# Rotary queries projected by tokens and then transposed, in a hybrid pooling and attention layer on eight cores

## The chip, the cores and the metric

The kernel runs on the 8 cores of one Trainium2 chip. Each core computes one batch element of 2048 tokens, and the cores exchange nothing. The metric is the device time of the slowest core, in microseconds (us). Matrix multiplications and matrix transposes run on TensorE (PE in the profile), elementwise work on VectorE (DVE), ScalarE (ACT) and GpSimd (POOL). SyncE (SP) issues most DMAs.

## The reference

One layer with two token mixers that read the same normalised input, a shared output projection, a residual and a final norm. The part that matters is mixer B, attention with a compressed query and key, and in it the rotary part of the query:

```python
q = (rmsnorm(c_q, q_norm_g) @ w_q_b).reshape(B, L, N_HEADS, QK_NOPE + QK_ROPE)   # 4 heads, 128 + 64
q_nope = q[..., :QK_NOPE]
q_rope = apply_rope(q[..., QK_NOPE:], cos[:, None, :], sin[:, None, :])
k_rope = apply_rope(k_r, cos, sin)                                               # one key for all heads
# apply_rope: x1, x2 = halves of 32; [x1 * cos - x2 * sin, x1 * sin + x2 * cos]
s = (einsum(q_nope, k_nope) + einsum(q_rope, k_rope)) * scale                    # block-causal, chunks of 64
```

The rest is: `h + concat(silu(gate) * pool_mixer, silu(gate) * attention) @ w_out`, where the pool mixer takes means over trailing windows of 2, 4, 8 and 16 tokens. 16 meta tokens stand in front of the sequence.

## The kernel before

The 2048 tokens are 16 tiles of 128 (tile 0 is the 16 meta tokens), taken two by two as 8 groups, p = 0 to 7. The program is one list of events, `plan`, that `schedule()` builds, and every engine walks through this list in order and does its own part of each event. So the order of the list is the order on each engine. The list begins with the names in `EARLY`, written out by hand, for groups 0 and 1 and for the latent work of groups 2 and 3. Then comes one stage for each of the groups 2 to 7. A stage holds the attention steps of its group (`sc`, a score block, and `pv`, the product with the values) and between them, at shares of the stage given by tables, the pooling of the same group (`POOLING`), the output projection of the group before (`PROJECT`) and the latent work of the group two ahead (`LATENT`). Stages 6 and 7 have no latent work.

The events that matter here, with the line of their matrix work and of what takes it out of PSUM:

- `sq`, `xs`, `xtr`, `lat`, `cn`, `ctr`: for one token tile, sum of squares (ACT, L683), scaling (DVE, L823), transpose to `xnT` (PE L441 for tiles 0 to 6, a DMA from tile 7, L1157), the latent projection (PE L456), its norm and the rotated key (DVE L848 to L861), and the transpose of the result to `cqT` and `keys` (PE L464, ACT L710 and L715).
- `qa`: the non-rotary queries of two heads (PE L485, ACT L727).
- `qr`: the rotary queries of two heads for all 256 tokens of a group, (p, hp) with hp = 0, 1. PE does four matmuls of 128x256 (L496): two for the projection and two for the projection with the halves of 64 swapped. DVE multiplies the 128x512 result by a table of cosines and sines (L879, into `tcs`) and adds the two halves, one add of 64x256 for each head (L884, into `qr`). The other 64 rows of each head in `qr` stay zero, set once by POOL.
- `v` (PE L507): `v p 0` and `v p 1` go to ACT (L721), `v p 2` to DVE (L892, `Vedge`).
- `win`, `mean`, `pm`: window sums and means on DVE (L906 to L930), then `pm` on PE (L542), which waits for `mean p 1` in its second half, `pm p 1`.
- `ga`, `pg`, `pi`: gate and pooling projections (PE L514, L532).
- `ot`: transpose of the attention output to `aoT`, two DMAs on SP (L1165), or PE for the last group. `op p i hf` (PE L567, DVE adds to `y`, L977) needs `wo`, `aoT` and `poT`.
- `load5`, in POOL's part of the list behind `lat8`, issues the half of `wo` that `op 0 0 0` needs first.

What ties the engines together is a ring of PSUM banks: each event that writes a bank on PE (all above but `sc` and `pv`) takes the next bank of the ring, and waits first until the bank's last contents have been taken out. Before the first score the ring has 8 banks, after it 3 (`NB`). So from then on such an event waits for the DVE or ACT part of the third one ahead of it.

`HOT` puts matmuls of zeros (L425) ahead of some early events. The functions that the diff touches:

Of the kernel before, what the change touches and what calls it, by code (L numbers as in the profile page):

```python
# [6 lines left out]
F32 = mybir.dt.float32  # L7
# [5 lines left out]
NMETA = 16  # L13
# [13 lines left out]
def attention_steps(p):  # L27
# [5 lines left out]
ON_PE = ("gb", "xtr", "lat", "ctr", "wa", "qa", "qr", "v", "ga", "pim", "pi", "pg", "pm", "ot", "op", "lot", "lop")  # L33
XT_DMA = 7
AHEAD = 2
# [5 lines left out]
    "qr0": 0.92, "qr1": 0.94}  # L41
# [33 lines left out]
def latents(p):  # L75
# [56 lines left out]
def schedule():  # L132
# [37 lines left out]
    for k in ("sq", "xs", "xtr", "lat", "cn", "ctr", "qr", "win", "mean", "pm", "ssq", "fin", "op", "sc", "pv", "ao"):  # L170
# [4 lines left out]
    for p in range(NP):  # L175
# [16 lines left out]
def build_nc(S):  # L192
# [17 lines left out]
    wqr_d = din("w_qr", (128, 2, 2, 2, 128))  # L210
# [6 lines left out]
    rot_d = din("rot_t", (128, NP, 768))  # L217
# [39 lines left out]
    with ExitStack() as es:  # L257
# [26 lines left out]
        wqr = sb("wqr", (128, 2, 2, 2, 128), BF16)  # L284
# [61 lines left out]
        d_aoT = [sem("d_aoT%d" % i) for i in range(2)]  # L346
        (d_grow, d_ident, d_psc, d_gfin, d_rotm, d_wlat, d_wlat2, d_wag, d_wpi, d_wpg, d_wo, d_wqT, d_wkT, d_wqr,
# [26 lines left out]
        def key_place(t):  # L374
# [420 lines left out]
        def dve(e):  # L795
# [9 lines left out]
            for ev in plan:  # L805
# [20 lines left out]
                elif kind == "cn":  # L826
# [426 lines left out]
```

## Time and profile before

| | us |
|---|---|
| median of 3 runs | 342.22 |
| lowest and highest | 341.86, 343.98 |
| span of the profiled execution, slowest core (core 1) | 341.8 |
| spans of the 8 cores in it | 335.2 to 341.8 |

| engine | busy us | share of the span | instructions |
|---|---|---|---|
| PE | 316.7 | 93% | 2378 |
| DVE | 206.0 | 60% | 448 |
| ACT | 210.3 | 62% | 446 |
| POOL | 62.8 | 18% | 129 |

The page is that of core 1. HBM was read for 33.70 MB and written for 8.39 MB. A matmul's "mean ns of one" is from its start to its end, and matmuls overlap in the array, so what a matmul costs PE is the distance from one start to the next in the timeline. "Idle before" is the time an engine stood still right before a group, with what ended it. The granted clock is 1.00 where TensorE ran at 2.4 GHz and 0.50 where it ran at 1.2 GHz.

### The profile page before, as it was taken

The page shows a single profiled execution, that of the slowest core. Times are in us where ns is not written, and L with a number is a line of the kernel's source. Part 1 is how long each engine was busy: PE and PEld are TensorE (multiplying, and loading weights), DVE is VectorE, ACT ScalarE, POOL GpSimd, SP SyncE. Part 2 cuts the span into 40 slices and gives each one's busy share as a digit, 9 for nine tenths or more (in the row PEclk, how much of TensorE's full clock was granted, in tenths as well). Part 3 has the DMA queues.
Part 4 walks back from the last instruction along what each step waited for, and adds up shares of the span by engine and source line. Part 5 has one row for each costly group of instructions (what it writes and reads, how often), then busy time and mean ns, then how long its engine had stood idle before and what let it go on. Part 6 is the DMA issues. An engine that isn't in the chain of part 4 may idle for free.

```text
span 341.8 us, 8055 instructions; the slowest of 8 cores (335.2 to 341.8 us)
## 1 busy us (share of the span) xinstructions
PE 316.7 (93%) x2378; PEld 200.4 (59%) x2378; DVE 206.0 (60%) x448; ACT 210.3 (62%) x446; POOL 62.8 (18%) x129
## 2 busy tenths in 40 slices
PE   4997699979499999999999999999999999999990
PEld 2345356847355855776577556856677656865650
DVE  1327823798459588767875687355673566046635
ACT  2656884777425775577557757566657557675624
POOL 5535840126002121003000210020000000000002
PEclk9999999999879999999999999999999999999996
DMA  7996999799915945363345032410035002500113
GB/s 135 197 236 139 190 207 207 160 193 230 171 58 169 240 117 153 123 204 31 94 150 144 1 96 76 144 61 3 0 125 153 3 3 77 140 0 2 52 74 123
DMA packets 29227, 39.99 MB, mean 117 GB/s; under 512 B 19553, under 2 KB 20081, under 8 KB 29186
## 3 DMA queue, kind: packets, MB, share of 16 engines
q1 hardware_dynamic: 26594, 31.87, 34.6%
q0 software_dynamic: 2448, 7.08, 13.5%
q10 hardware_dynamic: 144, 0.52, 0.5%
q8 instruction: 21, 0.34, 0.4%
q14 instruction: 20, 0.16, 0.2%
HBM read 33.70 MB, written 8.39 MB: 123 GB/s over the span
## 4 chain that ended last, share of the span: by engine, by line
PE 79%; DMA 8%; issue 3%; ACT 3%; POOL 3%; DVE 2%; DVEq 0%; ACTq 0%; SPq 0%; POOLq 0%
PE bank L625 17%; PE bank L567 15%; PE bank L532 15%; PE bank L645 8%; PE bank L514 8%; PE bank L456 5%; DMA wo<-w_o 4%; DMA xt<-x 3%; PE bank L485 2%; PE bank L496 2%; PE bank L590 2%; DMA xt<-meta 1%; PE bank L507 1%; PE bank L542 1%; PE bank L464 1%
## 5 line engine op out<-in xcount | busy, mean ns | idle before, releaser
L763 ACT ACTIVATE pTb<-bank 128x512 bf16<-128x512 f32 x128 | 75.0, 598 | 31.9 <-PE bank L625 29.0
L625 PE MATMUL bank<-qr,keys 128*128 128x512 bf16 (+1 forms) x160 | 54.6, 357 | 0.0
L625 PE MATMUL bank<-qa,keys 128*128 128x512 bf16 (+1 forms) x160 | 54.5, 357 | 0.0
L645 PEld LDWEIGHTS bank<-Vaug,pTb 128*128 128x128 bf16 x512 | 38.6, 98 | 21.3 <-issue 0.2
L645 PE MATMUL bank<-Vaug,pTb 128*128 128x129 bf16 x512 | 48.2, 220 | 0.0
L1037 POOL TENSOR_SCALAR stat<-stat 128x1 f32<-128x1 f32 (+1 forms) x31 | 7.5, 242 | 210.5 <-DVE junk L1015 157.9
L977 DVE TENSOR_TENSOR y<-bank,y 128x512 f32<-128x512 f32 x28 | 19.3, 689 | 26.2 <-PE bank L567 26.2
L567 PE MATMUL bank<-wo,poT 128*128 128x512 bf16 x112 | 30.5, 396 | 4.3 <-DMA wo<-w_o 4.3
L823 DVE SCALAR_TENSOR_TENSOR xs<-xt,stat,gin 128x1024 bf16<-128x1024 f32 (+1 forms) x17 | 21.6, 1279 | 16.6 <-POOL stat L1040 16.5
L514 PE MATMUL bank<-wag,xnT 128*128 128x512 bf16 x128 | 30.2, 379 | 0.0
L532 PE MATMUL bank<-xnT,wpi 128*128 128x256 bf16 x256 | 29.9, 273 | 0.0
L567 PE MATMUL bank<-wo,aoT 128*128 128x512 bf16 x112 | 29.8, 390 | 0.0
L532 PE MATMUL bank<-xnT,wpg 128*128 128x256 bf16 x256 | 29.6, 273 | 0.0
L532 PEld LDWEIGHTS bank<-xnT,wpi 128*128 128x128 bf16 x256 | 25.0, 98 | 5.0
L532 PEld LDWEIGHTS bank<-xnT,wpg 128*128 128x128 bf16 x256 | 25.0, 98 | 4.5
L456 PE MATMUL bank<-wlat,xnT 128*128 128x448 bf16 x128 | 26.2, 352 | 0.5 <-ACT xnT L689 0.5
L753 ACT ACTIVATE sgp<-bank 128x512 f32<-128x512 f32 x16 | 9.6, 597 | 26.1 <-PE bank L532 26.1
L906 DVE TENSOR_TENSOR ta<-pin 128x1084 f32<-128x1084 f32 x8 | 10.3, 1286 | 22.3 <-ACT pin L744 22.3
L1023 DVE SCALAR_TENSOR_TENSOR y<-y,stat,gfin 128x1024 f32<-128x1024 f32 x14 | 17.9, 1280 | 7.5 <-POOL stat L1040 7.5
L962 DVE SCALAR_TENSOR_TENSOR ao<-bank,rden,sga 128x128 bf16<-128x128 f32 x64 | 19.5, 346 | 3.4
L939 DVE SCALAR_TENSOR_TENSOR poT<-bank,psc,sgp 128x256 bf16<-128x256 f32 x32 | 13.9, 478 | 12.5 <-PE bank L542 10.0
L567 PEld LDWEIGHTS bank<-wo,poT 128*128 128x128 bf16 x112 | 10.8, 100 | 15.8 <-issue 6.6
(121 smaller groups left out, 526.4 us busy)
## 6 DMA issues: line engine op xcount, KB each, us to landing
xt<-x SPq DMA_DIRECT2D x15, 512.0 KB, 7.4
y<-x SPq DMA_DIRECT2D x14, 512.0 KB, 4.3
out<-y SPq DMA_DIRECT2D x14, 512.0 KB, 2.8
rot<-rot_t SPq DMA_DIRECT2D x8, 384.0 KB, 6.0
wo<-w_o POOLq DMA_DIRECT2D x4, 512.0 KB, 14.1
wag<-w_ag POOLq DMA_DIRECT2D x2, 512.0 KB, 11.4
wpg<-w_pg POOLq DMA_DIRECT2D x2, 512.0 KB, 14.7
wpi<-w_pi POOLq DMA_DIRECT2D x2, 512.0 KB, 17.0
```

What stands on the lines that cost most here:

```text
L456: ins = e.matmul(bank[0:M, 0:448], lhsT=xn_of(t)[:, c, :], rhs=wlat[:, c, :], start=(c == 0), stop=(c == 7))
L514: ins = e.matmul(bank[:, 0:512], lhsT=xn_of(2 * p + 1 + i)[:, c, :], rhs=wag[:, c, :], start=(c == 0), stop=(c == 7))
L532: ins = e.matmul(bank[:, 256 * g:256 * g + 256], lhsT=w[:, c, 128 * (2 * k + g):128 * (2 * k + g) + 128], rhs=xnT[p % 3][:, c, :], start=( ...
L567: ins = e.matmul(bank[:, 0:512], lhsT=src, rhs=wo[:, c, 512 * hf:512 * hf + 512], start=(c == 0), stop=(c == 7))
L625: ins = e.matmul(s_bank(st)[:, cols], lhsT=keys[:, half, which], rhs=of(q), start=(half == 0 and k == 0), stop=(half == 1), skip_group_che ...
L645: ins = e.matmul(o_ap(p, hp, h, i, 0, 129), lhsT=pt[:, 256 * h + 128 * i:256 * h + 128 * i + 128], rhs=Vaug[:, m, 2 * hp + h, 0:129], star ...
L763: e.activation(out=pt[:, :], in_=s[:, 0:512], func=AF.Exp, scale=SCALE).then_inc(s_ex, 1)
L823: e.scalar_tensor_tensor(out=xs[t % 3][0:M, :], in0=xt[t % 3][0:M, :], scalar=stat[0:M, 2 * t + 1:2 * t + 2], in1=gin[0:M, :], op0=ALU.mul ...
L939: ins = e.scalar_tensor_tensor(out=poT[p % 2][:, 2 * k + g, :], in0=bank[:, 256 * g:256 * g + 256], scalar=psc[:, 2 * k + g:2 * k + g + 1] ...
L962: e.scalar_tensor_tensor(out=ao[p % 2][:, i, c0:c0 + 128], in0=o_ap(p, hp, h, i, 0, 128), scalar=rden[:, r0 + i:r0 + i + 1], in1=sga[p % 2 ...
L977: e.tensor_tensor(out=yj, in0=bank[:, 0:512], in1=yj, op=ALU.add).then_inc(emptied[b], 1)
L1023: e.scalar_tensor_tensor(out=y[j % 3][:], in0=y[j % 3][:], scalar=stat[:, SB3 + 2 * j + 1:SB3 + 2 * j + 2], in1=gfin[:], op0=ALU.mult, op1 ...
```

## The change

The rotary queries are projected with tokens on the partitions. An event `qr p i` is now one token tile (i = 0, 1) with all four heads: two matmuls of 128x256. DVE multiplies the 256 columns twice, by cosines and by sines (one instruction with 512 results), with the table by tokens that the keys already use. Two adds, each of 128 partitions by 128 elements, write `qrot`, in which the zero blocks lie between the heads' blocks. The table of sines by features goes (`rot` has 256 columns for each group in place of 768), and the swapped half of `w_qr` goes too. A new event `qt p` transposes `qrot` to `qr`: for groups 0 to 2 by eight 128x128 transposes on PE and one DVE copy of 128x1024, for groups 3 to 7 by two DMAs issued by SP. In `LATENT`, `qr` moves from shares 0.92 and 0.94 of a stage to 0.58 and 0.72. In `EARLY`, the names `qr` keep their places and `qt0` to `qt3` are put in.

```diff
-    "qr0": 0.92, "qr1": 0.94}
+    "qr0": 0.58, "qr1": 0.72, "qt": 0.9}
...
-    cn1 ctr0 cn2 xs4 load2 ctr1 ctr2 wa0 lat3 wa1 load3 xtr4 v02 qr00 qr01 sq5 sq6 lat4 xs5 load4 v00 xtr5 xs6
+    cn1 ctr0 cn2 xs4 load2 ctr1 ctr2 wa0 lat3 wa1 load3 xtr4 v02 qr00 qr01 sq5 sq6 lat4 xs5 load4 v00 xtr5 qt0 xs6
...
+    if e[0] == "qt":
+        return e[1] < QT_DMA
...
-    rot_d = din("rot_t", (128, NP, 768))
+    rot_d = din("rot_t", (128, NP, 256))
...
-                    for half in range(2):
-                        for c in range(2):
-                            ins = e.matmul(bank[:, 256 * half:256 * half + 256], lhsT=wqr[:, c, hp, half, :],
-                                           rhs=cqT[p % 2][:, c, :], start=(c == 0), stop=(c == 1))
+                    after(("ctr", 2 * p + 1 + i))
+                    for c in range(2):
+                        ins = e.matmul(bank[:, 0:256], lhsT=cqT[p % 2][:, c, 128 * i:128 * i + 128], rhs=wqr[:, c, :],
+                                       start=(c == 0), stop=(c == 1))
                     ins.then_inc(filled[b], 1)
+                elif kind == "qt" and on_pe(ev):
+                    p = ev[1]
+                    e.wait_ge(s_qr, 2 * p + 2)
+                    for i in range(2):
+                        for h in range(4):
+                            ins = e.transpose(out=unit_bf(b)[:, 4 * i + h, :], in_=qrot[i][:, 128 * h:128 * h + 128],
+                                              identity=ident[:])
+                    ins.then_inc(filled[b], 1)
...
+                elif kind == "qt" and on_pe(ev):
+                    p = ev[1]
+                    e.wait_ge(filled[b], n)
+                    e.tensor_copy(out=qr[p % 3][:].rearrange("q a (h i t) -> q i a h t", h=2, i=2),
+                                  in_=unit_bf(b).rearrange("q (i a h) t -> q i a h t", i=2, a=2)).then_inc(emptied[b], 1)
...
+                elif kind == "qt" and not on_pe(ev):
+                    p = ev[1]
+                    e.wait_ge(s_sc, step_no[p - 3, 1, 2 * p - 5] + 1)
+                    e.wait_ge(s_qr, 2 * p + 2)
+                    for i in range(2):
+                        e.dma_start_transpose(out=qr[p % 3][:].rearrange("q a (h t) -> q (a h) t", h=2)[:, :, 128 * i:128 * i + 128],
+                                              in_=qrot[i][:, :]).then_inc(d_qt[p % 2], 16)
```

Three places show how the order moves. First DVE early in the program, around the scaling of tiles 5 and 6. Before (the two `xs` rows are tiles 5 and 6):

```order
L879 TENSOR_TENSOR tcs<-bank,rot_83 128x512
L884 TENSOR_TENSOR qr_87<-tcs 64x256 x2
L823 SCALAR_TENSOR_TENSOR xs_67<-xt_64,stat,gin 128x1024
L823 SCALAR_TENSOR_TENSOR xs_65<-xt_62,stat,gin 128x1024
L848 TENSOR_TENSOR kab<-lraw_76,rot_84 128x128
```

And of the changed kernel:

```order
L894 TENSOR_TENSOR tcs<-bank,rot_83 128x512
L908 TENSOR_TENSOR qrot_91<-tcs 128x2x2x32 x2
L840 SCALAR_TENSOR_TENSOR xs_67<-xt_64,stat,gin 128x1024
L914 COPY qr_87<-bank 128x2x4x128
L840 SCALAR_TENSOR_TENSOR xs_65<-xt_62,stat,gin 128x1024
L865 TENSOR_TENSOR kab<-lraw_76,rot_84 128x128
```

The copy out of the transposed queries now stands between the two scalings.

Second, DVE in the later part of stage 2, from the first half of `op 1 1` (`y`) to the pooling's result `poT`. Before:

```order
L977 TENSOR_TENSOR y_110<-bank,y_110 128x512
L958 RECIPROCAL rden<-bank 128x2
L962 SCALAR_TENSOR_TENSOR ao_106<-bank,rden,sga_90 128x128 x2
...
L915 TENSOR_TENSOR tb<-ta 128x257
L977 TENSOR_TENSOR y_110<-bank,y_110 128x512
L892 CAST Vedge<-bank 128x4x128
L924 SCALAR_TENSOR_TENSOR pld<-ta,pin 128x256
...
L939 SCALAR_TENSOR_TENSOR poT_97<-bank,psc,sgp 128x256 x2
L1023 SCALAR_TENSOR_TENSOR y_112<-y_112,stat,gfin 128x1024
L879 TENSOR_TENSOR tcs<-bank,rot_83 128x512
L884 TENSOR_TENSOR qr_88<-tcs 64x256 x2
```

Of the changed kernel:

```order
L1006 TENSOR_TENSOR y_112<-bank,y_112 128x512
L894 TENSOR_TENSOR tcs<-bank,rot_83 128x512
L908 TENSOR_TENSOR qrot_90<-tcs 128x2x2x32 x2
L987 RECIPROCAL rden<-bank 128x2
...
L944 TENSOR_TENSOR tb<-ta 128x257
L1006 TENSOR_TENSOR y_112<-bank,y_112 128x512
L921 CAST Vedge<-bank 128x4x128
L894 TENSOR_TENSOR tcs<-bank,rot_83 128x512
L908 TENSOR_TENSOR qrot_91<-tcs 128x2x2x32 x2
L953 SCALAR_TENSOR_TENSOR pld<-ta,pin 128x256
...
L968 SCALAR_TENSOR_TENSOR poT_99<-bank,psc,sgp 128x256 x2
```

Both rotations have moved from behind the pooling's result to places ahead of it.

Third, PE in the same part of stage 2, from the second half of `op 1 1` on. Before:

```order
L567 MATMUL bank<-wo,aoT_109 128x512 x4
L507 MATMUL bank<-wv,keys 128x512
L625 MATMUL bank<-qa_82,keys 128x512
...
L507 MATMUL bank<-wv,keys 128x512
L645 MATMUL bank<-Vaug,pTb_101 128x129 x4
...
L485 MATMUL bank<-cqT_78,wabs 128x256 x4
...
L542 MATMUL bank<-pld,wp 128x256 x2
...
L496 MATMUL bank<-cqT_78,wqr 128x256 x8
```

Of the changed kernel:

```order
L582 MATMUL bank<-wo,aoT_111 128x512 x4
L522 MATMUL bank<-wv,keys 128x512
L642 MATMUL bank<-qa_82,keys 128x512
...
L503 MATMUL bank<-wqr,cqT_78 128x256 x2
L642 MATMUL bank<-qa_82,keys 128x512
...
L522 MATMUL bank<-wv,keys 128x512
...
L494 MATMUL bank<-cqT_78,wabs 128x256 x4
...
L557 MATMUL bank<-pld,wp 128x256 x2
```

The eight matmuls behind `pm` have become two groups of two, one ahead of `op 1 1 1` and one between the two `v` here, so each `qr` now takes a bank of the ring among these events.

## Rows read from the trace of the kernel before

**Rows 1.** Core 1 by stretch: us, busy PE, PEld, DVE, ACT, POOL, PEclk, DMA share, GB/s.
```profile
67.00:92.20 25.20, 19.01 (x157) 13.23 (x155) 20.39 (x53) 17.44 (x43) 7.32 (x9) 0.97 1.03 176
92.20:106.80 14.60, 14.56 (x77) 7.80 (x78) 9.04 (x18) 4.04 (x7) 1.90 (x4) 0.81 0.29 90
106.80:138.80 32.00, 31.98 (x240) 20.85 (x239) 25.30 (x54) 21.77 (x49) 4.99 (x12) 1.00 0.69 177
```
**Rows 2.** Core 1's timeline around `op 0 0 0`: start, us, engine, line, [idle before].
```profile
92.24 1.87 PE L567 MATMUL bank<-wo,poT 128*128 128x512 bf16 x4 [4.29 <-DMA wo<-w_o]
93.90 1.91 PE L567 MATMUL bank<-wo,aoT 128*128 128x512 bf16 x4
...
73.37 1.28 DVE L823 SCALAR_TENSOR_TENSOR xs<-xt,stat,gin 128x1024 bf16<-128x1024 f32 x1
...
82.16 2.79 SPq L1165 DMA_TRANSPOSE aoT<-ao  x2
```
**Rows 3.** Chain that ended last, of core 3: start, us, what.
```profile
82.76 7.57 DMA aoT<-ao
90.46 2.75 PE bank L567 x12
...
101.47 1.73 PE bank L514 x8
...
105.50 3.49 PE bank L532 x32
```
**Rows 4.** Groups of instructions by form: busy us, mean ns of one, idle before.
```profile
L884 DVE TENSOR_TENSOR qr<-tcs 64x256 bf16<-64x256 f32 x32 | 13.4, 420 | 1.9
L848 DVE TENSOR_TENSOR kab<-lraw,rot 128x128 f32<-128x128 f32 x16 | 4.6, 286 | 0.7 <-DVE cn L861 0.5
L981 DVE COPY aoT<-bank 128x512 bf16<-128x512 bf16 x2 | 0.8, 422 | 1.1 <-PE bank L576 1.1
```
**Rows 5.** Core 1's timeline in the first 43 us, ACT, DVE and PE.
```profile
22.83 1.06 ACT L683 ACTIVATE sq<-xt 128x1024 bf16<-128x1024 f32 x1 [2.12 <-DMA xt<-x]
...
39.65 1.28 DVE L823 SCALAR_TENSOR_TENSOR xs<-xt,stat,gin 128x1024 bf16<-128x1024 f32 x1 [0.54 <-POOL stat L1040]
...
41.08 0.61 PE L441 MATMUL bank<-ident,xs 128*128 128x128 bf16 x8 [1.22 <-DVE xs L823]
```
**Rows 6.** DMA issues over the span: KB each, median us to landing.
```profile
rot<-rot_t SPq DMA_DIRECT2D x8, 384.0 KB, 6.0
...
aoT<-ao SPq DMA_TRANSPOSE x14, 2.5
```
**Rows 7.** DVE's timeline in stages 2, 3, 4 and 5 (core 1).
```profile
132.20 0.17 DVE L958 RECIPROCAL rden<-bank 128x2 f32<-128x2 f32 x1 [0.47 <-PE bank L653]
...
135.65 0.41 DVE L924 SCALAR_TENSOR_TENSOR pld<-tb,pin 128x256 bf16<-128x256 f32 x1
...
138.70 0.68 DVE L879 TENSOR_TENSOR tcs<-bank,rot 128x512 f32<-128x512 f32 x1
...
140.50 0.69 DVE L879 TENSOR_TENSOR tcs<-bank,rot 128x512 f32<-128x512 f32 x1 [0.17 <-DVE qr L884]
...
169.01 0.42 DVE L924 SCALAR_TENSOR_TENSOR pld<-tb,pin 128x256 bf16<-128x256 f32 x1
...
204.78 0.41 DVE L924 SCALAR_TENSOR_TENSOR pld<-tb,pin 128x256 bf16<-128x256 f32 x1
...
243.59 0.42 DVE L924 SCALAR_TENSOR_TENSOR pld<-tb,pin 128x256 bf16<-128x256 f32 x1
```
**Rows 8.** PE's timeline in the same stages: the matmuls of `pm p 1`.
```profile
136.21 0.38 PE L542 MATMUL bank<-pld,wp 128*128 128x256 bf16 x2
...
170.02 0.38 PE L542 MATMUL bank<-pld,wp 128*128 128x256 bf16 x2
...
206.68 0.38 PE L542 MATMUL bank<-pld,wp 128*128 128x256 bf16 x2
...
246.18 0.38 PE L542 MATMUL bank<-pld,wp 128*128 128x256 bf16 x2
```

More of the change, by code:

```diff
@@ L168, in schedule @@
     ev += [("add", i, hf) for i in range(2) for hf in range(2)] + [("last", 0), ("last", 1)]
-    for k in ("sq", "xs", "xtr", "lat", "cn", "ctr", "qr", "win", "mean", "pm", "ssq", "fin", "op", "sc", "pv", "ao"):
+    for k in ("sq", "xs", "xtr", "lat", "cn", "ctr", "qr", "qt", "win", "mean", "pm", "ssq", "fin", "op", "sc", "pv", "ao"):
         mine = [e for e in ev if e[0] == k]
@@ L311, in build_nc @@
         qa = [sb("qa%d" % i, (128, 2, 2, 256), BF16) for i in range(AHEAD + 1)]
-        rot = [sb("rot%d" % i, (128, 768), F32) for i in range(2)]
+        rot = [sb("rot%d" % i, (128, 256), F32) for i in range(2)]
         tcs_at = lo[0]
-        tcs = sb("tcs", (128, 2, 256), F32)
+        tcs = sb("tcs", (128, 2, 4, 64), F32)
         ident_f = sb("ident_f", (128, 130), F32, at=tcs_at)
         qr = [sb("qr%d" % i, (128, 2, 512), BF16) for i in range(AHEAD + 1)]
+        qrot = [sb("qrot%d" % i, (128, 512), BF16) for i in range(2)]
         sga = [sb("sga%d" % i, (128, 2, 512), F32) for i in range(2)]
@@ L346, in build_nc @@
         d_aoT = [sem("d_aoT%d" % i) for i in range(2)]
+        d_qt = [sem("d_qt%d" % i) for i in range(2)]
         (d_grow, d_ident, d_psc, d_gfin, d_rotm, d_wlat, d_wlat2, d_wag, d_wpi, d_wpg, d_wo, d_wqT, d_wkT, d_wqr,
@@ L606, in pe @@
                         after(("qa", p, hp))
-                        e.wait_ge(s_qr, 2 * p + hp + 1)
+                        if on_pe(("qt", p)):
+                            after(("qt", p))
+                        else:
+                            qt_landed(e, p)
                     if first("pads"):
                         e.wait_ge(s_kz, 1)
-                        e.wait_ge(s_qz, AHEAD + 1)
                     if i >= 3:
@@ L881, in dve @@
                     e.wait_ge(emptied[b], n)
+                    if p == 0:
+                        e.wait_ge(s_qz, 2)
+                    elif on_pe(("qt", p - 1)):
+                        b2, n2 = ring["qt", p - 1]
+                        e.wait_ge(filled[b2], n2)
+                    else:
+                        qt_landed(e, p - 1)
+                    to = qrot[i][:].rearrange("q (p s r) -> q p s r", p=2, s=4)[:, :, 0:4:3, :]
+                    by = tcs[:].rearrange("q a (p h) r -> q a p h r", p=2)
@@ L1048, in pool @@
             e.memset(keys[:, :, 0:PAD], 0.0).then_inc(s_kz, 1)
-            for x in qr:
+            for x in qrot:
                 e.memset(x[:], 0.0).then_inc(s_qz, 1)
```

58 lines of the change are left out of this document (27 added, 31 removed).

## The prediction

> **What bounds the kernel now.** I read the stretches first. From the start of stage 2 on, PE is busy for 31.98 of 32.00 us at a granted clock of 1.00, and the later stages look the same [rows 1]. So the stages are bound by what PE has to stream, and what stops PE for a moment is lost. The head is different. Between 67 and 92 us PE is busy for only 19.0 of 25.2 us, and the DMA engines are full (share 1.03). From 92 to 107 us the granted clock is 0.81 [rows 1]. The timeline shows why: PE stands still for 4.29 us before `op 0 0 0`, until `wo` lands, and starts it at 92.24 us [rows 2]. Then part of the work runs at the lower of TensorE's two clocks, 1.2 GHz.
>
> Core 3 shows how much that costs. From the second half of `op 0 0 0` to the first `ga` of stage 2 it takes 101.47 - 90.46 = 11.0 us [rows 3], and core 1 takes 106.8 - 93.9 = 12.9 us [rows 1, 2]. So the clock costs core 1 about 1.9 us. On core 3 what ends last ahead of `op 0 0 0` is the DMA of `aoT`, issued when `ao 0 1` is done, 7.57 us [rows 3]. The remaining stages are the same work on all cores, so the spread of 335.2 to 341.8 us is made in the head.
>
> **PE's own work.** A 128x256 matmul costs PE 3.49 / 32 = 0.109 us [rows 3]. Each `qr` event loses two, 0.22 us, and a group loses 0.44 us. Eight transposes take 0.61 us with their start, and 0.44 us if they stream as 128 columns each [rows 5]. So groups 0 to 2 gain nothing on PE, and groups 3 to 7 gain 0.44 us each. Four of these lie in stages 2 to 5, 1.75 us. Of group 3, 0.22 us lies behind the wait for `wo`.
>
> One page of the Trainium skill speaks against the transposes on PE. TensorE: Matmul & The Clock Gate, Part 4: PE-mode transpose, gives about 275 ns for a transpose of 128x128 in one kernel's context; by that figure the 24 added ones would take 6.6 us, an estimate, where the row's 0.61 us for eight makes at most 1.8 us.
>
> **DVE's work.** Before, one rotation starts 1.80 us before the next (138.70 to 140.50), with 0.17 us of waiting at its end and two adds of 420 ns in it [rows 4, 7]. The new multiply has the same 512 results. The trace has no 128x128 add with bf16 output, so I take the 286 ns of `kab`, of the same size; the bound above is the old 420. That makes a rotation 1.80 - 0.17 - 2 x 0.13 = 1.3 us, with 1.6 as the bound. The copy of 128x1024 from PSUM is not shown either. The 128x512 copy takes 422 ns [rows 4], so it takes between that and twice that, 0.84, and I take 0.7.
>
> **What the new places in the stages do.** This is the step that matters. The two rotations, 2.6 us, stood behind `pm p 1`, where nobody on PE waited soon. Now they stand ahead of `mean p 1`, and `pm p 1` on PE needs that mean. In stage 2 the mean ends at 135.65 + 0.41 = 136.06 us and `pm` starts at 136.21 [rows 7, 8]: DVE has no room there. The insertion absorbs DVE's 0.47 us of idle time [rows 7] and little else, so the mean ends about 2.0 us later, at 138.0. PE comes to `pm` at 136.2 + 0.4 = 136.6, since the new `qr` events are now ahead of it, and is held for about 1.4 us. Part of this hold comes earlier, at `v 4 0`, which waits for the bank of `op 1 1 1`, whose `y` add is behind the first rotation on DVE. Behind `pm` PE no longer has its old eight matmuls, 0.87 us. Stage 2: +0.44 + 1.4 - 0.87 = +1.0 us.
>
> The others by the same rule, from the mean's end to the start of `pm` [rows 7, 8]. Stage 3: 169.43 to 170.02, 0.6 us of room, the mean 2.1 us later, PE 0.44 later: held 1.1, net +0.7. Stage 4: 205.19 to 206.68, 1.5 us of room, mean 2.5 later (DVE's idle time lies ahead of the insertion there), held 0.7, net +0.2. Stage 5: 244.01 to 246.18, 2.2 us of room, no hold, net -0.4. Sum of the stages: +1.5 us where PE's saving alone would be -1.75. Bounds: -1.75 with no hold, and +3.5 with adds of 420 ns (0.5 us more in each of four stages).
>
> **DMAs of the rotation.** Ten transposes are added on SP, two in each of five groups, in pieces of the size of the `aoT` ones, 2.5 us to landing [rows 6]. `qt p` stands at 0.9 of stage p - 2, and scores of p begin a stage later; the next rotation that overwrites `qrot` begins at 0.58 of the next stage. Hidden, at 0. Without that cover each would cost its 2.5 us. They hold SP for about 2.8 us each pair [rows 2], ahead of the load and store of `fin`, whose `y` is used a stage later.
>
> **The head.** Eight loads of 384 KB [rows 6] become 128 KB. The first is queued ahead of the load of tile 3, which ends a wait of 2.12 us of ACT at 22.83 us [rows 5]. Behind it come latent projections of tiles 1 and 2. I take -1.7 us there; the bounds are 0 and the whole 2.12. Then `xs 6` on DVE (39.65 us) must wait for `qt0`: transposes behind `xtr5` on PE, then the copy. It can start only some 1.2 us after where it stood, and PE waits for it already (1.22 us, [rows 5]). Net -0.5.
>
> Up to `lat8` PE saves 0.44 on the two `qr` of group 1, then waits for the second rotation of group 1 (1.3 us of DVE beside 0.8 us of other work) before `qt1`, 0.6, and spends 0.44 each on `qt1` and `qt2`: about +1.0. So `wo` is issued some 0.5 us later than now. The `qt2` copy needs PE's transposes behind `lat7`, and `xs 9`, at 73.37 us [rows 2], is behind it: 2 us later, and so are `ctr7`, `ctr8` (PE held 0.9 us) and `ao 0 1`. PE comes to `op 0 0 0` 1.4 us later than now, and the DMAs of `aoT`, issued at 82.16 us on core 1 [rows 2], go out 2 us later. But DMA engines are full here, and two loads of `rot` give them 0.5 MB less, near 2.5 us at the 176 GB/s of the stretch [rows 1]. So I let `wo` land where it did and `aoT` about 92.3 us. The wait falls from 4.3 to 2.5 us, partly split by the first four matmuls. Core 1 would reach stage 2 at 92.3 + 12.7 - 0.2 = 104.8 us, 2.0 sooner, if the low clock stays as it is or a little shorter. The bounds are -4 us (no low clock, `aoT` by 92) and +3.
>
> **Sum.** 341.8 - 2.0 + 1.5 = 341.3 us for the profiled execution. The median of the runs lies 0.4 above it: 341.7.
>
> **The rivals.**
> - *DVE has room after all.* The rotations fit between their neighbours, the stages give the whole -1.75, and the shorter wait for `wo` also takes away the low clock (-1.9 beyond the -2.0). For it: DVE is busy 60% of the span. Against it: the 0.15 us of room in stage 2. It gives 342.2 - 1.75 - 3.9 = 336.6, and half of it 339.
> - *The late `aoT` decides* (slower). If the transposes take core 3's 7.57 us [rows 3] or more also from their new start, they land 2 us later; the clock still falls, on more cores than now, since the wait is as long. It costs +2 in place of -2.0: 342.2 + 2 + 1.5 = 345.7. It decides as soon as the saved bytes don't shorten the DMA backlog by 2 us. For it: `ao 0 1` is compute. Against it: share 1.03 with less to move.
> - *The transposes on PE are dear.* Eight take 0.61 us in the head's rows; if eight took over 2 us, three groups would put PE 5 us later: 347. The trace speaks against it. This is also the case by the page's 275 ns, named above.
> - *PE's saving alone*, the head unchanged and no holds: 342.2 - 1.75 = 340.4, within the first case's range.
>
> **How the numbers follow.** The first case 0.55, own range 339 to 344. Room on DVE 0.23. Late `aoT` 0.17. Dear transposes 0.02. The saving alone 0.03. The range of 8 in 10 leaves out the best part of the second case and the worst of the third: 337.5 to 345.6. About 1% (3.4 us) is what a measurement of this kernel can tell from no change. Faster by more than that is under 338.8: 0.24. Slower is over 345.6: 0.14. Within: 0.62.
>
> **What would show it.** In the profile after: PE idle or held before the matmuls of `pm p 1` in stages 2 and 3, with the mean as releaser, and DVE without idle time from the `y` add of `op p-1 1 0` to `poT`. Stage 2 longer by about 1.0 us and stage 5 shorter by 0.4. The two DMAs of each `qt` landed long before anyone asks. `xs 6` behind a copy of some 0.7 us, ACT's wait for tile 3 gone or short, and a start of stage 2 at 103 to 106 us. I am wrong in the stages if they each shrink by 0.44, and in the head if `aoT` lands after 94 us, or if the granted clock never falls.

## The result and the profile after

| | before | after |
|---|---|---|
| median of 4 runs of each on one chip, us | 343.1 | 349.4 |
| ratio to the kernel before (95% interval) | | 1.016 (1.011 to 1.020) |
| spans of the 8 cores in the profiled execution, us | 335.2 to 341.8 | 341.3 to 346.2 |
| mean of these spans, us | 338.4 | 344.9 |
| HBM read, MB | 33.70 | 31.34 |

The change makes the kernel 1.6% slower. One of the four runs after it took 371.0 us with four cores at a lower granted clock; the ratio leaves that run out, and the median of the other three is 349.2 us. I had forecast no change, 341.7 us, with 345.6 us as the upper end of the range.

To see where the time goes I cut the span at marks that every core has: the start of the square of tile 3 (`sq 3` on ACT, which shows when tile 3 has landed), the issue of `wo` and of `aoT`, and the first matmul of `ga` in each stage. These are starts in the timeline, read on all cores; the head rows are means of the 8 cores, the stage rows those of core 1.

| us | before | after | difference | predicted |
|---|---|---|---|---|
| `sq 3` | 21.7 | 21.5 | -0.2 | -1.7 |
| `sq 3` to `xs 6` | 16.9 | 18.5 | +1.6 | +1.2 |
| `xs 6` to the issue of `wo` | 39.6 | 42.7 | +3.1 | +1.0 |
| issue of `wo` to issue of `aoT` | 3.9 | 5.8 | +1.9 | +1.5 |
| issue of `aoT` to stage 2 | 21.0 | 18.6 | -2.4 | -4.0 |
| start of stage 2 | 103.1 | 107.1 | **+3.9** | **-2.0** |
| stage 2 | 32.03 | 33.31 | +1.3 | +1.0 |
| stage 3 | 34.45 | 35.42 | +1.0 | +0.7 |
| stage 4 | 37.09 | 37.42 | +0.3 | +0.2 |
| stage 5 | 39.74 | 39.29 | -0.4 | -0.4 |
| sum of the stages | 143.3 | 145.4 | **+2.1** | **+1.5** |

So the stages went nearly as forecast, and the head went the other way. The mean span grew by 6.5 us, and these two make 6.0 of it. The forecast of the head was worked out for core 1, the slowest before, and the table has means. The latest core's stage 2 starts at 106.6 us before (core 1) and at 108.7 us after (core 2), 2.1 us later, so the head goes the other way by this measure too, by less.

The stages first. PE and the pooling in stages 2 and 3 of the changed kernel, core 1's timeline:

```profile
131.57 0.38 PE L503 MATMUL bank<-wqr,cqT 128*128 128x256 bf16 x2
...
133.10 0.38 PE L522 MATMUL bank<-wv,keys 128*128 128x512 bf16 x1 [0.71 <-DVE y L1006]
...
135.53 0.38 PE L557 MATMUL bank<-pld,wp 128*128 128x256 bf16 x2 [0.54 <-DVE pld L953]
...
170.46 0.38 PE L557 MATMUL bank<-pld,wp 128*128 128x256 bf16 x2 [0.70 <-DVE pld L953]
```

These are the two holds that the prediction named: `v 4 0` waits for the bank behind the `y` add, and `pm p 1` for the mean (before: [rows 8], no wait). In place of 0.47 us of idle time in [rows 7] DVE has none there:

```profile
132.16 0.68 DVE L1006 TENSOR_TENSOR y<-bank,y 128x512 f32<-128x512 f32 x1
132.76 0.68 DVE L921 CAST Vedge<-bank 128x512 bf16<-128x512 f32 x1
133.36 0.68 DVE L894 TENSOR_TENSOR tcs<-bank,rot 128x512 f32<-128x512 f32 x1
134.22 0.49 DVE L908 TENSOR_TENSOR qrot<-tcs 128x128 bf16<-128x128 f32 x2 [0.17 <-DVE tcs L894]
134.63 0.42 DVE L953 SCALAR_TENSOR_TENSOR pld<-ta,pin 128x256 bf16<-128x256 f32 x1
```

A rotation takes 134.63 - 133.36 = 1.27 us, as predicted (1.3). By stretches, stages 2 to 5 of core 1 (columns as in [rows 1]); there PE was busy without a gap, here it is idle for 1.26, 0.88 and 0.47 us:

```profile
103.94:137.25 33.31, 32.05 (x239) 20.44 (x237) 26.63 (x59) 21.23 (x46) 4.99 (x12) 1.00 0.71 163
137.25:172.67 35.42, 34.54 (x263) 22.18 (x261) 24.74 (x55) 23.18 (x51) 5.15 (x12) 1.00 0.55 110
172.67:210.09 37.42, 36.95 (x287) 23.93 (x285) 24.86 (x56) 25.36 (x55) 5.15 (x12) 1.00 0.36 89
210.09:249.38 39.29, 39.29 (x310) 25.60 (x308) 22.27 (x53) 25.44 (x55) 3.44 (x8) 1.00 0.24 68
```

Now the head. First `qt0`: DVE and PE of core 7 (before, of core 1: [rows 5]).

```profile
37.49 1.28 DVE L840 SCALAR_TENSOR_TENSOR xs<-xt,stat,gin 128x1024 bf16<-128x1024 f32 x1 [0.92 <-POOL stat L1069]
40.08 0.69 DVE L914 COPY qr<-bank 128x1024 bf16<-128x1024 bf16 x1 [1.31 <-PE bank L511]
40.69 1.27 DVE L840 SCALAR_TENSOR_TENSOR xs<-xt,stat,gin 128x1024 bf16<-128x1024 f32 x1
...
39.36 0.61 PE L511 MATMUL bank<-ident,qrot 128*128 128x128 bf16 x8
42.11 0.61 PE L450 MATMUL bank<-ident,xs 128*128 128x128 bf16 x8 [2.13 <-DVE xs L840]
...
44.19 4.20 PE L465 MATMUL bank<-wlat,xnT 128*128 128x448 bf16 x16
```

The copy waits 1.31 us for PE, `xs 6` stands behind the copy, and PE waits 2.13 us for `xs 6`, where it waited 1.22 us [rows 5]. Then the matmuls of `lat5` and `lat6` run partly at the lower clock: 16 of them take 3.19 us at the full clock. In the kernel before four cores of eight took 3.19 us here and the others 3.4 to 4.3; in the changed kernel all eight take 3.6 to 4.8 us. Next `qt1`, in PE's timeline of the same core:

```profile
65.06 0.61 PE L511 MATMUL bank<-ident,qrot 128*128 128x128 bf16 x8 [0.89 <-DVE qrot L908]
65.50 0.38 PE L503 MATMUL bank<-wqr,cqT 128*128 128x256 bf16 x2
...
67.20 3.65 PE L547 MATMUL bank<-xnT,wpi 128*128 128x256 bf16 x32 [0.40 <-DVE tcs L894]
```

The third loss is one that I had not thought of. It stands on DVE, ahead of `ctr7` (rows of DVE, then POOL, then PE, core 7):

```profile
83.29 1.15 DVE L865 TENSOR_TENSOR kab<-lraw,rot 128x128 f32<-128x128 f32 x1
84.36 1.27 DVE L869 SCALAR_TENSOR_TENSOR cn<-lraw,stat,gqkv 128x256 bf16<-128x256 f32 x1
85.55 0.34 DVE L872 SCALAR_TENSOR_TENSOR cn<-lraw,stat,gqkv 128x128 bf16<-128x128 f32 x1
...
86.33 0.29 DVE L865 TENSOR_TENSOR kab<-lraw,rot 128x128 f32<-128x128 f32 x1 [0.17 <-DVE cn L878]
86.54 0.48 DVE L869 SCALAR_TENSOR_TENSOR cn<-lraw,stat,gqkv 128x256 bf16<-128x256 f32 x1
...
83.04 1.19 POOL L1108 DMA_DIRECT2D wo<-w_o  x2
84.24 2.86 POOL L1123 TENSOR_SCALAR gfin<-gfin 128x1024 f32<-128x1024 f32 x1
...
86.31 0.38 PE L473 MATMUL bank<-ident,cn 128*128 128x128 bf16 x4 [1.92 <-DVE cn L878]
```

`kab` takes 1.15 us where the next one takes 0.29, and `cn` 1.27 where the next takes 0.48: together 1.65 us more, while POOL issues `wo` and multiplies the final gains. It is so on six cores. On cores 4 and 6, where POOL still waits for the gains at that time, both have their normal length, and `aoT` is issued 4.5 us after `wo` instead of 6.2. Such a hold was there before the change too, on two cores (5 and 6, one `cn` longer by 1.3 and 1.7 us); on the other six `aoT` was issued 3.65 us after `wo`. Behind all this PE starts `op 0 0 0` at 94.60 us on core 7 and at 92 to 97 us on all. On five cores it waits there no longer than 0.2 us and on core 0 for 0.38 us. On the two cores without the hold it waits longest: on core 6 for `wo`, and on core 4 for 2.02 us, which the profile puts down to ACT, although on core 0 PE starts this event ahead of that part of ACT. The row of core 6, and then the stretch on core 7, in which the clock is high:

```profile
96.00 1.02 PE L582 MATMUL bank<-wo,poT 128*128 128x512 bf16 x4 [2.84 <-DMA wo<-w_o]
```

```profile
94.60:107.87 13.27, 11.90 (x76) 6.70 (x75) 10.20 (x26) 6.12 (x9) 1.65 (x4) 1.00 0.40 100
```

It was 0.81 in this stretch on core 1 before [rows 1]. So the 4.29 us of [rows 2] and its low clock are gone, as work of other engines took their place; that is the -2.4 us of the table.

### The profile page after: what moved, and what is told of

Same layout as the page of the kernel before. It is cut to its first block, busy times and chain, and to the rows that moved or that the text cites. A ratio compares the mean times of both kernels' runs of the same rounds, so it can differ in the third digit from the quotient of the medians.

```text
span 346.2 us, 8068 instructions; the slowest of 8 cores (341.3 to 346.2 us)
## 1 busy us (share of the span) xinstructions
PE 316.4 (91%) x2370; PEld 197.9 (57%) x2370; DVE 202.6 (59%) x451; ACT 211.4 (61%) x446; POOL 60.0 (17%) x128
## 3 DMA queue, kind: packets, MB, share of 16 engines
HBM read 31.34 MB, written 8.39 MB: 115 GB/s over the span
## 4 chain that ended last, share of the span: by engine, by line
PE 64%; DMA 11%; DVE 10%; issue 7%; SPq 2%; ACT 2%; POOL 2%; DVEq 1%; ACTq 0%; POOLq 0%
PE bank L642 14%; PE bank L547 13%; PE bank L582 10%; PE bank L529 7%; PE bank L662 7%; PE bank L465 5%; DMA xt<-x 3%; DMA ident_f<-ident 3%; DMA aoT<-ao 2%; DVE tcs L894 2%; DMA out<-y 2%; PE bank L605 1%; DMA y<-x 1%; DVE y L1006 1%; PE bank L494 1%
## 5 line engine op out<-in xcount | busy, mean ns | idle before, releaser
L662 PEld LDWEIGHTS bank<-Vaug,pTb 128*128 128x128 bf16 x512 | 38.6, 98 | 21.5 <-issue 0.5
L1006 DVE TENSOR_TENSOR y<-bank,y 128x512 f32<-128x512 f32 x28 | 19.3, 689 | 21.3 <-PE bank L582 18.6
L582 PE MATMUL bank<-wo,aoT 128*128 128x512 bf16 x112 | 28.7, 379 | 0.7 <-DMA aoT<-ao 0.5
L582 PE MATMUL bank<-wo,poT 128*128 128x512 bf16 x112 | 28.7, 379 | 0.0
L465 PE MATMUL bank<-wlat,xnT 128*128 128x448 bf16 x128 | 27.3, 362 | 0.9 <-ACT xnT L706 0.9
L547 PEld LDWEIGHTS bank<-xnT,wpi 128*128 128x128 bf16 x256 | 24.9, 98 | 5.6 <-issue 0.7
L465 PEld LDWEIGHTS bank<-wlat,xnT 128*128 128x128 bf16 x128 | 12.7, 101 | 13.7 <-issue 3.3
L700 ACT ACTIVATE sq<-xt 128x1024 bf16<-128x1024 f32 (+1 forms) x17 | 17.9, 1056 | 3.6 <-DMA xt<-x 3.4
```

The lines of the kernel that those rows point to most:

```text
L465: ins = e.matmul(bank[0:M, 0:448], lhsT=xn_of(t)[:, c, :], rhs=wlat[:, c, :], start=(c == 0), stop=(c == 7))
L547: ins = e.matmul(bank[:, 256 * g:256 * g + 256], lhsT=w[:, c, 128 * (2 * k + g):128 * (2 * k + g) + 128], rhs=xnT[p % 3][:, c, :], start=( ...
L582: ins = e.matmul(bank[:, 0:512], lhsT=src, rhs=wo[:, c, 512 * hf:512 * hf + 512], start=(c == 0), stop=(c == 7))
L662: ins = e.matmul(o_ap(p, hp, h, i, 0, 129), lhsT=pt[:, 256 * h + 128 * i:256 * h + 128 * i + 128], rhs=Vaug[:, m, 2 * hp + h, 0:129], star ...
L700: e.activation(out=sq[0:M, :], in_=xt[t % 3][0:M, :], func=AF.Square, accum_out=stat[0:M, 2 * t:2 * t + 1]).then_inc(s_sq, 1)
L1006: e.tensor_tensor(out=yj, in0=bank[:, 0:512], in1=yj, op=ALU.add).then_inc(emptied[b], 1)
```

## The experiments

In what follows, "head" is the time from `sq 3` to stage 2 (mean of the cores; 81.4 before, 85.6 after), "stages" the sum of stages 2 to 5 (core 1; 143.3 before, 145.4 after). The mean head of one profiled execution differs by 0.7 us between the changed kernel and experiment 1, which have the same head, so smaller differences are not read.

**1. The stages' places undone** (`e1_stage_late`)

```diff
-    "qr0": 0.58, "qr1": 0.72, "qt": 0.9}
+    "qr0": 0.92, "qr1": 0.94, "qt": 0.96}
```

> The changed kernel with one thing undone: in the stages the two `qr` stand again at shares 0.92 and 0.94, behind `pm p 1`, and `qt` at 0.96. Theory A (the places of the rotations cost the stages their time): stages 2 to 5, which last 33.3, 35.4, 37.4 and 39.3 us in the changed kernel, last about 31.6, 34.0, 36.7 and 39.3 us, that is 0.44 us less than in the kernel before, and the time is about 349.4 - 3.8 = 345.6 us. Rival B (the ten DMA transposes, or the new rotation itself, cost the time): the stages stay within 0.3 us of the changed kernel's, 349 us.

Measured: 344.6 us, ratio to the kernel before 1.008 (1.006 to 1.011), as all ratios below. Stages 31.68, 34.01, 36.65 and 39.30 us, sum 141.6, each within 0.1 us of the forecast. PE is idle nowhere, which the stretch of stage 2 shows (core 1):

```profile
106.50:138.18 31.68, 31.66 (x239) 20.43 (x237) 24.87 (x53) 21.36 (x48) 4.98 (x12) 1.00 0.77 180
```

Theory A holds: the conversion with its DMA transposes gives 0.4 us in each stage, and the two new places take 3.8 us.

**2. The kernel before with only the new places** (`e4_before_qr_early`)

```diff
-    "qr0": 0.92, "qr1": 0.94}
+    "qr0": 0.58, "qr1": 0.72}
```

> The kernel before with one thing of the change alone: its two `qr` of a stage stand at shares 0.58 and 0.72 in place of 0.92 and 0.94; its own rotation (1.6 to 1.8 us each on DVE) is kept. Theory A (the place costs): DVE's `mean p 1` comes about 3 us later, stages 2 to 5 grow by some 2.3, 1.9, 1.4 and 0.7 us, and the time is about 343.1 + 5 = 348 us, from 346 to 349.5. Rival B (the place is harmless, the new instructions cost): within 1 us of the kernel before, 343 us.

Measured: 348.4 us, ratio 1.020 (1.015 to 1.025). Stages 34.05, 36.60, 38.24 and 40.08 us: 2.0, 2.2, 1.2 and 0.3 us longer, 5.7 in sum. The holds are the same, and longer, since the old rotation is (core 1):

```profile
130.86 0.38 PE L507 MATMUL bank<-wv,keys 128*128 128x512 bf16 x1 [0.77 <-DVE y L977]
...
133.70 0.38 PE L542 MATMUL bank<-pld,wp 128*128 128x256 bf16 x2 [0.96 <-DVE pld L924]
```

The place alone costs, with the old rotation more than with the new one.

**3. The three `qt` of the head later** (`e2_early_later`)

```diff
-xtr5 qt0 xs6 ... load6 v12 ... pim qt1 qr20 sc000 qa20 pi00 pi01 xtr7 ... win03 qt2 lat8 ... qa31 win11
+xtr5 xs6 ... load6 qt0 v12 ... pim sc000 qa20 pi00 qt1 pi01 qr20 xtr7 ... win03 lat8 ... qa31 qt2 win11
```

> The changed kernel with only the hand-written head changed: `qt0` stands behind `load6`, ahead of `v 1 2`; `qt1` behind `pi 0 0`, with `qr 2 0` behind `pi 0 1`; `qt2` behind `qa 3 1`. Theory A (the head's loss is made by in-order waits at the three `qt`): `xs 6` again comes about 16.8 us after the square of tile 3 (18.4 in the changed kernel), PE waits no longer behind `pim`, and stage 2 starts at 103 to 105 us on all cores instead of 104 to 108.7; the time is about 346 to 347 us. Rival B (the added transposes and copies themselves, or slower DMAs, cost it): stage 2 starts later than 107 us on most cores, 349 us.

Measured: 345.7 us, ratio 1.011 (1.007 to 1.014); head 83.3 us, stage 2 from 102.0 to 106.7 us, `xs 6` 17.2 us after `sq 3`. A is right: the head gets 2.3 of its 4.2 us back, and the time is 0.3 us under its range.

**4. Both** (`e3_both`)

> Both edits of the two runs before it, so that the conversion stays and only places change. Theory A: the gains add, about 3.8 and 3, which gives 342 to 343 us, level with the kernel before or 1 us under it. Rival B: 348 us or more. A third possibility, that an earlier stage 2 loses its gain again because `aoT` or `wo` now end last ahead of `op 0 0 0`: 344 to 345 us.

Measured: 343.9 us, ratio 1.003 (0.999 to 1.006); head 83.1, stages 141.7. The gains add: by the ratios to the changed kernel they are 0.7% and 0.5% alone and 1.3% together. The time is 0.9 us above A's range, but not as the third possibility has it, since the head is no longer than in experiment 3 and PE waits for `wo` or `aoT` at `op 0 0 0` on cores 0 and 3 only. What is left of the head's loss shows on PE and DVE of core 1:

```profile
73.41 4.59 PE L465 MATMUL bank<-wlat,xnT 128*128 128x448 bf16 x16 [0.83 <-DMA xnT<-xs]
...
67.11 0.69 DVE L894 TENSOR_TENSOR tcs<-bank,rot 128x512 f32<-128x512 f32 x1 [1.80 <-PE bank L503]
67.98 0.49 DVE L908 TENSOR_TENSOR qrot<-tcs 128x128 bf16<-128x128 f32 x2 [0.17 <-DVE tcs L894]
68.39 2.48 DVE L840 SCALAR_TENSOR_TENSOR xs<-xt,stat,gin 128x1024 bf16<-128x1024 f32 x2
```

`xs 7` and `xs 8` stand behind `qr 2 0`, whose PE part now comes late, and `lat7` waits for the transpose of tile 7 and then runs slowly, on seven cores of eight.

**5. `qt0` alone later** (`e5_qt0_only`)

> The changed kernel with `qt0` alone moved, from between `xtr5` and `xs6` to behind `load6`, ahead of `v 1 2`. Theory A (xs 6 behind the copy, then the low clock after PE's longer wait): `xs 6` comes 16.8 us after the square of tile 3 instead of 18.4, PE's wait ahead of `xtr6` is 1.2 us instead of 2.1, and the 16 matmuls of `lat5` and `lat6` take 3.2 us again on most cores instead of 4.2; the first score comes 22.5 to 24 us after `xs 6`, where the changed kernel has 25 to 26. Rival B (the low clock there has nothing to do with the wait): the same 4.2 us on nearly all cores, and 25 to 26 us from `xs 6` to the first score.

Measured: 345.9 us in the one run that can be compared, so what counts is its profile. `xs 6` comes 17.2 us after `sq 3`, PE's wait ahead of `xtr6` 1.22 us, and `lat5` with `lat6` 3.19 us on three cores, up to 4.4 on the others. From `xs 6` to the first score 24.9 us, which is between the two theories. The head is 83.4 us. So `qt0` is 2.2 of the head's 4.2 us: 1.3 directly, and 0.7 in `lat5` and `lat6`, whose 16 matmuls take 3.7 us on average where the changed kernel has 4.4. All three `qt` later (experiment 3) gave no more than this one, 83.3 us.

**6. `xs 7` and `xs 8` ahead of `qt1` and `qr 2 0`** (`e6_xs_first`, on top of both)

```diff
-pim sc000 qa20 pi00 qt1 pi01 qr20 xtr7 pv000 xtr8 sc001 xs7 sc010 xs8 sq9
+pim xtr7 xs7 sc000 qa20 xtr8 xs8 pi00 qt1 pi01 qr20 pv000 sc001 sc010 sq9
```

> The run with both edits, and beside them one more place in the head: `xs 7` and `xs 8` stand ahead of the copy of `qt1` and of the rotation of `qr 2 0`, which in that run held them, so that `lat7` waited 0.78 us for the transpose of tile 7 and ran 16 matmuls in 4.87 us. Theory A: `lat7` waits no longer and its 16 matmuls take 3.2 to 3.9 us; stage 2 starts 81 to 82 us after the square of tile 3, where that run has 83.1 and the kernel before 81.4; the time is about 342 us. Rival B (the low clock there comes from the wait for ACT at `v 1 1`, which stays): `lat7` is still slow and the start of stage 2 gains under 0.5 us; 343.5 us.

Measured: 340.5 us, ratio 0.995 (0.992 to 0.999); head 80.6 us, stages 141.9 on core 0 (the head as a mean of all). PE of core 0:

```profile
71.55 0.38 PE L522 MATMUL bank<-wv,keys 128*128 128x512 bf16 x1 [1.61 <-ACT Vaug L738]
71.93 1.67 PE L465 MATMUL bank<-wlat,xnT 128*128 128x448 bf16 x8
74.06 1.67 PE L465 MATMUL bank<-wlat,xnT 128*128 128x448 bf16 x8 [0.46 <-DMA xnT<-xs]
```

The wait of 1.6 us for ACT stays, the one for the DMA behind it is gone from `lat7`, and the clock is full, on all eight cores. A holds for `lat7`; the head and the time came out lower than it said. This kernel is the first under the kernel before.

**7. The control: the same order in the kernel before** (`e11_before_xs_first`)

> The kernel before with one thing moved in the head, as a control: `xs 7` and `xs 8` ahead of the rotation of `qr 2 0`, that event behind `pi 0 1`. If the gain of the run with `xs 7` and `xs 8` ahead comes from the conversion of the queries, this kernel stays within 1 us of the kernel before, 342.2 us. If that gain is only from this order, which the kernel before could have had too, it takes 341 us or less.

Measured: 341.7 us, ratio 0.997 (0.995 to 0.999); head 81.0, stages unchanged at 143.3. By its number it is the first case, within 1 us, but it is a gain all the same, since the interval stays under 1. So part of the gain of experiment 6 could be had without the conversion, but not that of the stages, which is 1.5 to 1.7 us on most cores. The two ratios, 0.995 and 0.997, have overlapping intervals: the times do not show what the conversion alone gives at its best places, only the stages do.

**8. The gains' multiplication behind `ao 0 1`** (`e8_gain_later`, on the changed kernel)

```diff
                         e.wait_ge(d_gfin, 16)
+                        e.wait_ge(s_ao, 8)
                         e.tensor_scalar(out=gfin[:], in0=gfin[:], scalar1=32.0, scalar2=None,
```

> The changed kernel with one wait added on POOL: the multiplication of the final gains, 2.85 us, starts only when `ao 0 1` is done. In the changed kernel DVE's `kab` and `cn` take 1.15 and 1.27 us (elsewhere 0.28 and 0.48) on the six cores where they lie beside POOL's issue of `wo` and the start of this multiplication, and on the two cores where they don't, `aoT` is issued 4.5 us after `wo` and not 6.2 us. Theory A (the multiplication slows DVE): `kab` takes 0.28 and `cn` 0.48 us on all cores, and `aoT` is issued 4.5 us after `wo` on all of them, 1.65 us sooner; the time falls by 0 to 1.6 us. Rival B (POOL's issue of the DMA slows DVE): `kab` still takes 1.15 us and `aoT` is issued 5.3 us after `wo`.

Measured: 347.6 us, ratio 1.016 (1.011 to 1.021). DVE, POOL and PE of core 1:

```profile
83.55 0.29 DVE L865 TENSOR_TENSOR kab<-lraw,rot 128x128 f32<-128x128 f32 x1
83.76 0.48 DVE L869 SCALAR_TENSOR_TENSOR cn<-lraw,stat,gqkv 128x256 bf16<-128x256 f32 x1
...
83.31 1.19 POOL L1108 DMA_DIRECT2D wo<-w_o  x2
87.92 2.80 POOL L1124 TENSOR_SCALAR gfin<-gfin 128x1024 f32<-128x1024 f32 x1 [3.42 <-DVE ao L991]
...
96.10 1.02 PE L582 MATMUL bank<-wo,aoT 128*128 128x512 bf16 x4 [1.51 <-DMA aoT<-ao]
```

`aoT` is issued 4.5 us after `wo` on all eight cores, so it is the multiplication that slows DVE, and not the issue of the DMA, which lies beside `kab` here too. But the ratio is the changed kernel's: on five cores PE now waits 1.5 to 1.7 us for `aoT` again, as four cores did before the change. So most of the 1.65 us is taken back by the wait for the DMA. Not all of it need be: the head of this profile is 84.4 us, where the two profiles with this hold and the same head have 85.6 and 84.9, and the ratios, each known to 0.5%, cannot tell 1.65 us from nothing.

**9. `rot` loads made wide again** (`e9_padded`, on the changed kernel)

```diff
-    rot_d = din("rot_t", (128, NP, 256))
+    rot_d = din("rot_t", (128, NP, 704))
```

> The changed kernel with the eight loads of `rot` made wider again, 704 columns and 352 KB each in place of 256 and 128 KB (the added columns are never read; all other work is as in the changed kernel). My prediction's step (the saved bytes bring tile 3 in 1.7 us sooner, and `wo` some 2.5 us): the square of tile 3 starts at about 23 us on average where the changed kernel has 21.5, and the time is 1 to 2 us longer, 351 us. Rival B (the bytes of `rot` are worth nothing, since the DMAs that PE waits for are ahead of them or land in time anyhow): the square of tile 3 at 21.5 us on average and the time within 0.5 us of the changed kernel's, 349.4 us.

Measured: 348.7 us, ratio 1.018 (1.012 to 1.024), `sq 3` at 21.4 us on average. B holds: the bytes of `rot` are worth nothing that can be seen here. Over all runs the mean start of `sq 3` lies between 20.6 and 21.7 us, so the 0.2 us between the kernels before and after is no difference either.

**10. Experiment 6 with the multiplication moved** (`e7_xs_first_gain`)

> The run with `xs 7` and `xs 8` ahead, and beside it POOL's multiplication of the final gains behind `ao 0 1`. That run has one of DVE's `kab` and `cn` slowed on each core and issues `aoT` 4.0 to 5.0 us after `wo`. Theory A (the multiplication holds `ao 0 1`, but behind it PE waits for the DMAs of `wo` and `aoT` whenever it comes sooner): `aoT` is issued 3.1 to 3.7 us after `wo`, and the time falls by less than 1 us from 340.5 us. Rival B (the held `ao 0 1` still sets the end): it falls by 1.3 us, to 339.2 us.

Measured: 341.0 us, ratio 0.994 (0.992 to 0.997), `aoT` 3.6 to 3.9 us after `wo`. No gain over experiment 6, as A has it.

**11. All eight `qt` on PE** (`e10_all_pe`, experiment 6 with `QT_DMA = 8`)

> The run with `xs 7` and `xs 8` ahead, with all eight transposes on PE in place of the DMAs for groups 3 to 7. Theory A (the DMA transposes are hidden and cost nothing, those on PE cost their 0.44 us each, and the copies find DVE free behind `pm p 1`): stages 2 to 5 last 32.1, 34.45, 37.1 and 39.7 us, each 0.44 us longer than with DMAs, and the time is 340.5 + 2.2 = 342.7 us. Rival B (the DMA transposes cost something that the stages hide from me): the stages grow by less than 0.3 us each or not at all, and the time is 341 us or less.

Measured: 359.6 us, ratio 1.051 (1.047 to 1.055), stages 35.92, 40.64, 41.13 and 42.30 us. Both theories missed by 17 us, and the rows say why. PE of core 5 at the end of stage 2, and its stretch behind:

```profile
132.76 0.67 PE L503 MATMUL bank<-wqr,cqT 128*128 128x256 bf16 x4
133.27 0.39 PE L662 MATMUL bank<-Vaug,pTb 128*128 128x129 bf16 x4
136.94 1.01 PE L511 MATMUL bank<-ident,qrot 128*128 128x128 bf16 x8 [3.28 <-DVE qrot L908]
```

```profile
136.94:141.16 4.22, 4.22 (x17) 1.98 (x18) 1.91 (x4) 0.00 (x0) 0.79 (x2) 0.50 0.59 155
```

With the DMA, SP waits for the rotation, and nobody minds. On PE `qt p` stands close behind `qr p 1` in the list, with one `pv` between them, so PE waits 3.28 us for DVE, and then runs at a granted clock of 0.50 for 4 us. I had counted the 0.44 us of work and not the wait that the place brings, the same mistake as in the head. What transposes on PE at a better place would cost was not tried.

**12. Both `pi` and both tile transposes earlier** (`e12_pi_first`, on experiment 10)

```diff
-pim xtr7 xs7 sc000 qa20 xtr8 xs8 pi00 qt1 pi01 qr20
+pim xtr7 xtr8 xs7 sc000 pi00 pi01 xs8 qa20 qt1 qr20
```

> The run with `xs 7` and `xs 8` ahead and the gains' multiplication behind `ao 0 1`, with one more place in the head. There SP issues the transpose of tile 7 only at the end of `pi 0 1` on PE, and that of tile 8 behind a load of `xt`, 2.4 us later, so that `lat8` waits up to 1.7 us. Here `pi 0 0` and `pi 0 1` stand ahead of `qa 2 0` and `qt1`, and both transposes ahead of the loads. Theory A (the order of the head still sets the end): `lat8` starts 1.9 to 2.1 us after `lat7` on all cores, stage 2 starts 0.5 to 1.5 us sooner after the square of tile 3 than there, and the time is 339.5 to 340.5 us. Rival B (from here on the DMAs of `wo` and `aoT` set the end of the head): the wait turns up ahead of `op 0 0 0` and the time stays at 340.5 to 341 us.

Measured: 339.3 us against 343.6 for the kernel before in the same session, ratio 0.988 (0.985 to 0.990). `lat7` and `lat8` run without a gap, 3.19 us on all eight cores. But in the profiled execution the head is 80.9 us, the same as in experiment 10, with a wait of 1.4 to 1.5 us for `aoT` on three cores. So the time is what A gave, and the profile does not show the step that A gave for it. It is the fastest kernel measured here, 2.8% faster than the changed one by their ratios (0.988 / 1.016). Its order was not tried in the kernel before, so how much of its 1.2% needs the conversion stays open.

## Why the prediction was wrong

- **The stages, +1.5 us: right.** Sign and order in all four stages are right, the sum is 2.1. The holds came at `v 4 0` and `pm p 1`, with the releasers named. Against experiment 1 they cost 1.6, 1.4, 0.8 and 0 us in stages 2 to 5, where the forecast had 1.4, 1.1, 0.7 and 0. Experiments 1 and 2 show the place as their cause, undone and alone.
- **The price of the operations: right.** Rotation 1.27 us (1.3), copy 0.69 (0.7), eight transposes on PE from 65.06 to 65.50, 0.44 us. The rival of the dear transposes falls. At the 275 ns each of the Trainium skill, TensorE: Matmul & The Clock Gate, Part 4: PE-mode transpose, eight would take 2.2 us, an estimate; the trace does not agree, with 0.44 us.
- **The DMA transposes at 0: right.** In experiment 1 the stages shrink by 0.35 to 0.44 us each, PE's whole saving or nearly, with all ten of them in place.
- **The head, -2.0 us: wrong, and this is the step that made the prediction wrong.** It came out at +3.9 on average, and at +2.1 by the latest core. Its first term, tile 3 landing 1.7 us sooner because `rot` is smaller, measured 0.2, and experiment 9 shows the bytes to be worth nothing. I had taken the better part of the 2.12 us in [rows 5] without a row that tied this wait to the load of `rot`. What does set the landing of tile 3 stays open. The other gain, that the wait for `wo` shrinks since the saved bytes let `wo` land where it did, had the same root (and 0.5 MB at 176 GB/s are near 3 us, not 2.5). The wait did vanish on most cores, but because PE came later.
- **The head's holds: right in kind, too small.** The prediction had `aoT` going out 2 us later than now; it goes out 6.3 us later (82.1 to 88.5 us on average). The copy of `qt0` cost 1.6 us and not 1.2. Between `xs 6` and the issue of `wo` I had counted 1.0 us, and it was 3.1: behind PE's longer wait `lat5` and `lat6` ran partly at the low clock on all cores (with `qt0` moved away three cores have the full clock, experiment 5), and `qt1` held PE for 0.89 and then 0.40 us. From `wo` to `aoT` another 1.9 us came: 0.9 on every core, and on average 1.0 more because DVE's operations slowed beside POOL's multiplication, by 1.65 us, on six cores where it had been two. Experiment 8 shows that most of this last part was hidden behind the DMAs.
- **The clock.** I had given the low clock a price only where it stood before the change, behind the wait for `wo`. That one did vanish. A new one came where PE's wait grew from 1.22 to 2.13 us: behind the shorter wait four cores had the full clock there, behind the longer one none.
- **The rival of the late `aoT`** had the right sign and a wrong mechanism. The mark that the prediction gave for a wrong head, `aoT` landing after 94 us, came true: on core 7 the two DMAs, issued from 89.21 us on, land 5.1 and 5.8 us after their issue. But the transposes are not slow, and PE hardly waits for them. All that stands ahead of them is late.

## What to carry to other kernels

When every engine walks through one list in order, an operation that goes back and forth between two engines costs what each of them waits at its place, and its own duration is the smaller part: here 0.44 us of transposes and a copy of 0.69 us cost 2.2 us at `qt0`, and 3.3 us of waiting plus a slow clock when the same transposes stood right behind their producer. Put the second half of such a step as late in the list as its reader allows, and the work that starts a DMA (`xs 7`) ahead of it. And count a gain from saved bytes only where a row shows the wait to be for those bytes.

## What the runs showed of the hardware

- DVE operations that read two operands from SBUF were held while POOL began a multiplication of 128x1024 in float32: `kab` 1.15 us in place of 0.29 and `cn` 1.27 in place of 0.48, in experiments 3 and 4 one operation or pair by 0.8 to 1.7 us on ten of the sixteen cores. With the multiplication moved they had their normal length (experiment 8). DVE operations with one operand in PSUM, `ao` and `poT`, kept their length beside it. The Trainium skill, SBUF — State Buffer, in its section on the two separate sides of SBUF, describes a lock: DVE and GpSimd share a port pair, and an operation of DVE with two SBUF inputs blocks against an operation of GpSimd that reads SBUF, for the whole of the instruction. The trace agrees in which operations are hit, and less in how long. On core 7 the slow `kab` starts 0.95 us ahead of the recorded start of the multiplication (84.24 us), the slow `cn` ends 1.39 us behind it, and `kab` at 86.33 and `cn` at 86.54 us, still beside the recorded 2.86 us, have their normal length. Spans on POOL are rough, so the trace cannot say where the multiplication really began and ended.
- PE came to half the clock behind a wait of 3.28 us (experiment 11, granted clock 0.50 for 4.2 us). Behind the wait of 1.62 us at `v 1 1` alone `lat7` ran at the full clock on all eight cores in experiments 6 and 12. With 0.83 us more of waiting right behind it (experiment 4, core 1) 16 matmuls took 4.59 us in place of 3.19, and seven cores were slow like this; core 7, with 0.91 us more, was not. Nor does the length of one wait decide it: before the change all cores waited 1.22 us ahead of `xtr6`, and four of them ran `lat5` and `lat6` at the full clock, four partly at the low one.
